# The middle tap of a three-tap convolution: from a diagonal matrix on TensorE to a multiply-add on VectorE

### What is the reference?

```python
def conv3(x, w):
    pad = [(0, 0)] * (x.ndim - 2) + [(1, 1), (0, 0)]
    xp = jnp.pad(x, pad)
    return w[0] * xp[..., :-2, :] + w[1] * xp[..., 1:-1, :] + w[2] * xp[..., 2:, :]

def odd_mixer(h, w_in, conv_w, w_out, rows):
    bg, cg, hv = jnp.split(h @ w_in, 3, axis=-1)
    xc = cg * hv
    ...                      # conv3 on sequences of 256 tokens (context) or rows of 64 (latent)
    return (bg * yc) @ w_out
```

### What was edited?

Before, a convolution began with one matmul over all tokens of the group (the middle tap, `start=True`), and the matmuls of the left and right taps were added to it. After, TensorE makes the side taps alone. VectorE then adds the middle tap, xc times the tap's weight of each channel, in place on the bank in PSUM, first for the latent and then for the context tokens, and `mixed` multiplies with bg after both. The eight diagonal matrices of the middle tap are no longer built.

```diff
--- before.py
+++ after.py
@@ -800,12 +800,12 @@
                 b = pbank[("conv", m)] + gi
                 nseg, n = SEGS[gi]
                 claim(b)
-                pe.matmul(PS[b][:, 0:b_ - a], dg[:, 8 + m, :], xc[:, r, a:b_], start=True, stop=False)
                 for s in range(nseg):
                     o0 = s * n
-                    pe.matmul(PS[b][:, o0 + 1:o0 + n], dg[:, m, :], xc[:, r, a + o0:a + o0 + n - 1], start=False, stop=False)
-                    inst = pe.matmul(PS[b][:, o0:o0 + n - 1], dg[:, 16 + m, :], xc[:, r, a + o0 + 1:a + o0 + n], start=False,
-                                     stop=(s == nseg - 1))
+                    pe.matmul(PS[b][:, o0 + 1:o0 + n], dg[:, m, :], xc[:, r, a + o0:a + o0 + n - 1], start=(s == 0), stop=False,
+                              skip_group_check=True)
+                    inst = pe.matmul(PS[b][:, o0:o0 + n - 1], dg[:, 8 + m, :], xc[:, r, a + o0 + 1:a + o0 + n], start=False,
+                                     stop=(s == nseg - 1), skip_group_check=True)
                 inst.then_inc(*mm.up("conv", m, gi))
             freed(("conv", m), lambda gi: ve.at("mix1", m, gi))
 
@@ -1517,8 +1517,9 @@
                     dve.wait_ge(*ve.at("mod", sh_l, sh_which, 1))
                     dve.tensor_copy(hT[:, :, 768:770], mod[sh_l][:, sh_which * 8:sh_which * 8 + 8, :]).then_inc(*ve.up("sh", n))
                 if n == 2:
-                    for j in range(3 * mg, 3 * mg + 3):
-                        dve.tensor_scalar(dg[:, j, :], ident[:, :], vecBT[:, 56 + j:57 + j], None, OP.mult).then_inc(*ve.up("dg"))
+                    for j in range(2 * mg, 2 * mg + 2):
+                        tap = 56 + j if j < 8 else 64 + j
+                        dve.tensor_scalar(dg[:, j, :], ident[:, :], vecBT[:, tap:tap + 1], None, OP.mult).then_inc(*ve.up("dg"))
 
         def scaled(n, key, out, bias, *sig):
 
@@ -1548,10 +1549,16 @@
         def mixed(m):
             for gi in (1, 0):
                 a, b_, c = GRPS[gi]
+                ps = PS[pbank[("conv", m)] + gi][:, 0:b_ - a]
                 dve.wait_ge(*mm.at("conv", m, gi))
+                dve.scalar_tensor_tensor(ps, xc[:, m % 2, a:b_], vecBT[:, 64 + m:65 + m], ps, OP.mult, OP.add).then_inc(*ve.up("conv", m, gi))
+            for gi in (1, 0):
+                a, b_, c = GRPS[gi]
+                ps = PS[pbank[("conv", m)] + gi][:, 0:b_ - a]
+                dve.wait_ge(*ve.at("conv", m, gi))
                 dve.wait_ge(*ve.at("bg", m, gi))
-                dve.scalar_tensor_tensor(mix1T[:, m, a:b_], tb[:, m % 2, a:b_], wbias[1][:, 3 * m + 2, c:c + 1],
-                                         PS[pbank[("conv", m)] + gi][:, 0:b_ - a], OP.add, OP.mult).then_inc(*ve.up("mix1", m, gi))
+                dve.scalar_tensor_tensor(mix1T[:, m, a:b_], tb[:, m % 2, a:b_], wbias[1][:, 3 * m + 2, c:c + 1], ps, OP.add, OP.mult
+                                         ).then_inc(*ve.up("mix1", m, gi))
 
         for m in range(8):
             if m >= 2:
```

### What does the profiler show before the change?

The page is one execution under the profiler, slowest core; times in us unless marked ns, Lnnn a source line. Parts: engine busy times, 40 slices in busy tenths (PEclk is TensorE's granted clock), DMA queues, the critical chain, the costliest instruction groups (busy, mean ns, idle before and its releaser), DMA issues.

```text
span 688.3 us, 12477 instructions; the slowest of 8 cores (685.0 to 688.3 us)
## 1 busy us (share of the span) xinstructions
PE 644.3 (94%) x4367; PEld 383.7 (56%) x4367; DVE 366.5 (53%) x816; ACT 300.4 (44%) x515; POOL 44.4 (6%) x87
## 2 busy tenths in 40 slices
PE   0699999879899999999999999999999999999995
PEld 0245645436566655665665656666665656444584
DVE  0273545564384546766998215665557666411234
ACT  0745745437443468777221213111268777510111
POOL 1000000100000000000100000010000000000000
PEclk9889999999999999999999999999999999999998
DMA  8999997742689999697799999899784668550013
GB/s 227 147 167 203 221 202 118 105 94 79 117 138 159 171 165 171 113 158 129 109 159 171 172 169 170 151 168 169 111 149 87 122 93 153 93 92 1 1 47 137
DMA packets 17931, 93.03 MB, mean 135 GB/s; under 512 B 2384, under 2 KB 5840, under 8 KB 8144
## 3 DMA queue, kind: packets, MB, share of 16 engines
q0 software_dynamic: 11088, 78.78, 69.6%
q1 hardware_dynamic: 6784, 13.48, 6.1%
HBM read 165.78 MB, written 5.24 MB: 248 GB/s over the span
## 4 chain that ended last, share of the span: by engine, by line
PE 90%; ACT 3%; DVE 2%; issue 2%; DMA 2%; SPq 0%; DVEq 0%; ACTq 0%
PE ps L678 53%; PE ps L357 17%; PE ps L881 12%; PE ps L414 2%; DMA vecBT<-vecB 2%; PE ps L437 1%; PE ps L375 1%; PE ps L433 1%; ACT sqo L995 1%; PE ps L374 0%; ACT nsq L917 0%; DVE xT L1583 0%; DVE bst L1372 0%; PE ps L551 0%; PE ps L807 0%
## 5 line engine op out<-in xcount | busy, mean ns | idle before, releaser
L678 PE MATMUL ps<-hT,ring 128*128 128x512 bf16 (+1 forms) x1408 | 232.8, 326 | 0.3 <-DVE wbias L1530 0.3
L678 PEld LDWEIGHTS ps<-hT,ring 128*128 128x128 bf16 x1408 | 137.4, 98 | 88.8 <-issue 0.5
L1532 DVE TENSOR_TENSOR tq<-ps,rstd 128x256 f32<-128x256 f32 (+1 forms) x160 | 87.8, 555 | 66.9 <-ACT aT L1166 34.0
L1163 ACT ACTIVATE rl<-tq,wbias 128x256 f32<-128x256 f32 (+1 forms) x128 | 76.3, 606 | 27.1 <-DVE tq L1532 25.9
L881 PE MATMUL ps<-aT,ring 128*128 128x512 bf16 (+1 forms) x512 | 83.8, 326 | 1.1 <-DVE tq L1532 1.1
L678 PE MATMUL ps<-aT,ring 128*128 128x512 bf16 (+1 forms) x512 | 84.2, 326 | 0.0
L1233 DVE SCALAR_TENSOR_TENSOR prod<-ring,scB 128x1024 bf16<-128x1024 bf16 x64 | 76.1, 1218 | 0.0
L881 PEld LDWEIGHTS ps<-aT,ring 128*128 128x128 bf16 x512 | 50.0, 98 | 34.9 <-issue 1.6
L1151 ACT ACTIVATE hT<-xT,Amod 128x256 bf16<-128x256 f32 (+1 forms) x48 | 26.8, 605 | 95.2 <-DVE xT L1495 95.2
L678 PEld LDWEIGHTS ps<-aT,ring 128*128 128x128 bf16 x512 | 49.9, 98 | 32.3
L1166 ACT ACTIVATE aT<-rl 128x768 bf16<-128x768 f32 x64 | 54.0, 843 | 5.9
(11 more groups left out here) (143 smaller groups left out, 660.3 us busy)
## 6 DMA issues: line engine op xcount, KB each, us to landing
ring<-l_ffn_w POOLq DMA_DIRECT2D x32, 1024.0 KB, 15.6
ring<-l_w_mod POOLq DMA_DIRECT2D x24, 1024.0 KB, 16.8
ring<-l_w_in POOLq DMA_DIRECT2D x14, 1024.0 KB, 21.1
xT<-xin SPq DMA_DIRECT2D x4, 768.0 KB, 10.5
xo<-xoth SPq DMA_DIRECT2D x3, 1024.0 KB, 25.1
ring<-l_w_out POOLq DMA_DIRECT2D x4, 768.0 KB, 12.8
ns<-Sfp SPq DMA_DIRECT2D x8, 256.0 KB, 2.3
ring<-l_w_out POOLq DMA_DIRECT2D x2, 1024.0 KB, 14.0
```

What stands on the lines that cost most here:

```text
L678: inst = pe.matmul(PS[b][:, 0:width], w[:, k, m * 128:(m + 1) * 128], rhs(k), start=(first and k == ks[0]), stop=(last and k == ks[-1]))
L1163: act.activation(rl[:, m % 2, a:b_], tq[m % 3][:, a:b_], AF.Relu, bias=wbias[2 * l][:, m, c:c + 1]).then_inc(*ac.up("relu", l, m, gi))
L1532: dve.tensor_tensor(out[:, a:b_], PS[b][:, 0:b_ - a], rstd[:, a:b_], OP.mult).then_inc(*ve.up(*sig, gi))
```

### What were the times without the change?

| | |
|---|---|
| time, median of 3 executions | 690.19 us (689.37 to 718.96) |
| the profiled execution | 689.33 us; its span on the slowest core 688.3 us (cores 685.0 to 688.3) |
| busy share: TensorE, VectorE, ScalarE, GpSimd | 94%, 53%, 44%, 6% |
| chain that ended last | 90% TensorE |
| the convolution's stage, 423 to 492 us: granted clock | 1.00 in each stretch looked at |
| 441 to 450 us (one block m): TensorE busy, VectorE busy | 9.00 us, 5.66 us of 9.00 us |
| 480 to 492 us (last block): TensorE busy, VectorE busy | 12.00 us, 6.53 us of 12.00 us |

### Faster or slower?

New time over old: 0.9965, so close to no change.

| | before | after |
|---|---|---|
| median | 689.41 us | 686.98 us |
| profiled execution; its span on the slowest core | 689.33; 688.3 us | 687.55; 686.5 us |
| ratio | | 0.9965, 95% interval 0.9951 to 0.9978 |
| stage of the convolution, blocks 0 to 6, on TensorE | 62.98 us | 60.71 us |
| last block, to the output product behind it | 11.68 us | 11.35 us |

The kernel became 2.4 us faster, and the interval, times 689.4, reaches from 1.5 to 3.4 us. Disturbed executions, such as the one of 718.96 us before, are left out of the ratio. The predicted time was 687.7 us, counted from 690.2 us.

The account below looks back on a forecast made before the run. The prediction took TensorE to bound the kernel where the change acts, busy without a gap in the convolution stage. Its sum, -2.6 + 0.2 = -2.4 us, led from 690.2 to about 687.7 us, range 685.5 to 690.3 us.

Parts of the forecast that it names:

- the first term: Convolution on TensorE: two matmuls fewer per block, 0.32 us each block, 2.6 us over eight blocks, all on the path.
- TensorE bounds the stage, and a matmul costs the distance from its start to the next start: Convolution stage: TensorE busy without a gap at full clock; it pays starts, 0.11 + 0.21 us, not durations 0.27 and 0.38.
- VectorE's additions fit into idle time in the first seven blocks: Blocks 0 to 6: VectorE's added 1.2 us per block fills 1.27 us idle before hv's context half; TensorE should not notice.
- The last block costs 0.2 us of new waiting: Last block's output product, eighth step: VectorE ends near 492.6, TensorE gets there at 492.5; 0.2 us waiting, semaphores included.
- The matrices no longer built save nothing: The eight matrices no longer built save VectorE time where it had slack: a gain of nothing.

### Why was the prediction right?

The prediction was 2.4 us less, from 690.2 to 687.7 us: 2.6 us of TensorE's time saved, less 0.2 us of new waiting in the last block. The comparison gave 2.4 us less, from 689.41 to 686.98 us. **The cause of the gain is the time that sixteen matmuls held TensorE, the engine that was never idle in this stage.** With these matmuls left out and nothing put in their place the kernel stood at 0.9964 of the time before, the changed kernel at 0.9965. That the two figures of 2.4 agree is in part luck: the interval of the comparison reaches from 1.5 to 3.4 us, and between fixed points of TensorE's order the gain is 2.60 us, the first term alone.

- *TensorE bounds the stage, and a matmul costs the distance from its start to the next start.* Right. Two starts 0.11 us apart (256 columns) and two 0.21 us apart (512 columns) gave 0.32 us per block; the trace after showed 0.324 us per block over the first seven blocks (62.98 us before, 60.71 after) and 0.33 in the eighth (11.68 and 11.35), 2.60 us in all. With the durations in the rows, 0.27 and 0.38 us, the sum would have been 5.2 us, twice too much. With each of these matmuls made three times the kernel took 694.25 us against 688.77, and 5.2 us more between the fixed points, for twice the work that the change removed. The granted clock in this stage is 1.00. By the Trainium skill, "TensorE: Matmul & The Clock Gate", section "Back-to-back issue gap", the gap from an isolated matmul of N columns at the full clock to the next is about N/2.4 + 2.5 ns; for 256 and 512 columns that makes an estimate of 0.109 and 0.216 us, and these traces agree with it. The same section gives about 131 ns as sustained spacing at 512 columns; these traces disagree, with 0.21 to 0.22 us, and by that figure the gain would have been smaller than it was.
- *VectorE's additions fit into idle time in the first seven blocks.* Right, with a gap in the working. They hold VectorE for 1.05 us per block (1.2 had been assumed). Put in alone, with every matmul kept, they left the kernel at a ratio of 1.0000 (0.9990 to 1.0009), and a wait of 1.27 us for TensorE, in the block looked at, went down to 0.42. What the working left out is that the convolution becomes 0.32 us shorter as well, which takes as much from VectorE's room: in the changed kernel about 0.1 us of that wait was left. It did no harm, since a block has more idle time than that one wait: with the additions made twice, another 1.05 us in each block, the seven blocks took 60.71 us, the same as in the changed kernel.
- *The last block costs 0.2 us of new waiting.* This term was too large: no matmul came later. With the addition left out, the stretch from the last block's start to the end of its first fifteen matmuls behind the convolution was the same as in the changed kernel, 8.16 + 2.40 us. The working put the end of VectorE's chain 2.3 us behind the start of the output product (492.6 less 490.3) and TensorE's need 2.2 us behind it. The timeline at the last convolution of the kernel after, core 3: the additions, the output product with its weight loads, the product with bg:

```profile
487.14 1.19 DVE L1554 SCALAR_TENSOR_TENSOR ps<-xc,vecBT,ps 128x256 f32<-128x256 bf16 x2 [1.75 <-PE ps L807]
...
487.20 2.05 PEld L678 LDWEIGHTS ps<-mix1T,ring 128*128 128x128 bf16 x14
487.31 3.09 PE L678 MATMUL ps<-mix1T,ring 128*128 128x256 bf16 x18
488.24 1.13 DVE L1560 SCALAR_TENSOR_TENSOR mix1T<-tb,wbias,ps 128x256 bf16<-128x256 f32 x2
489.49 0.52 PEld L678 LDWEIGHTS ps<-mix1T,ring 128*128 128x128 bf16 x4 [0.24 <-issue]
```

VectorE is done at 489.37, 2.06 us behind the start of the output product at 487.31 and not 2.3, chiefly since the additions took 1.10 us and not 1.2, and since a wait of 0.17 us between the two groups, which VectorE had before, is gone. TensorE needs the result behind 14 matmuls. At 0.325 us for two of them, as between the starts measured above, they take 2.28 us, which is until 489.59. The fifteenth weight load did wait for it, with a pause of 0.24 us, and began at 489.49, still ahead of that time; with the addition left out this pause is gone. The 18 matmuls run on as one unbroken group. How thin the margin is was shown by making the addition twice: 1.05 us more work for VectorE made the last block 0.99 us longer, so under 0.1 us was to spare.

- *The matrices no longer built save nothing.* Consistent with the runs, though not tried by itself. VectorE built them between 347.7 and 414.9 us, ahead of the first fixed point, while TensorE was busy for 78.00 of the 78 us from 345 to 423. The gain behind that point is the 2.60 us of the matmuls in full; a few tenths of a microsecond ahead of it could not be told, since the cores reach the point almost 4 us apart.

The interval of the comparison is 1.9 us wide, close to the gain itself. What settles the size is the distance between two fixed points of TensorE's order, which is 62.98 or 62.99 us before and 60.71 us after on every core where both points stand in the trace, and not the medians.

### What carries over to other kernels?

Where one engine runs without a gap through a stage, each instruction taken off it is worth the distance to the next start, and what another engine takes over is free as long as its idle time in the same round covers it. That round becomes shorter by what the first engine gains (here 0.32 us a block), so count the idle time in the round as it will be. Look for the one place where a result is awaited soon, here the last block: its margin was under 0.1 us, where the others took another microsecond of work without delay. A change of a third of a per cent is best read between two marks that both kernels share, since cores and executions differ by more than it in what lies outside.

### What did the runs show of the hardware?

- A matmul over 63 columns with a weight load of its own came 0.03 us after the one ahead (486.63, 486.66, 486.69, core 3 after), though each weight load is shown with 0.10 us. Weights for short matmuls were thus not what paced TensorE here: the twelve side-tap matmuls of a block took 0.67 us together.
- VectorE's multiply-add in place on a PSUM bank, with a bfloat16 operand from SBUF, took 0.48 and 0.75 us for 256 and 512 elements, close to the product out of PSUM into SBUF with a float32 operand (0.47 and 0.74; means over eight blocks, core 3 after). No price of writing back to PSUM shows in these figures, though the operands differ in type as well.
- In the last block of the changed kernel the fifteenth weight load of the output product paused for 0.24 us while the matmuls ran on unbroken (core 3, 489.49; the same pause on five more cores). With VectorE's work 1.05 us longer the matmuls themselves came 0.99 us later. A result that came later thus held back the weight load first, and the matmuls after less than 0.1 us more.
